# Four partition blocks of a lag table computed by TensorE in place, instead of one block spread by ScalarE's copies

**Profiler page.** How to read it: one execution, slowest core, us unless ns; L and a number is a source line. 1 busy time by engine, 2 the same in 40 slices (tenths; PEclk the granted TensorE clock), 3 DMA queues, 4 the chain that set the end, 5 groups by cost and what they waited for, 6 DMA issues and landing times.

```text
span 1481.8 us, 28178 instructions
## 1 busy us (share of the span) xinstructions
PE 1423.3 (96%) x10882; PEld 1323.7 (89%) x10882; DVE 1138.1 (77%) x2260; ACT 776.3 (52%) x1583; POOL 370.9 (25%) x414
## 2 busy tenths in 40 slices
PE   7899999998999999998899999899999999999998
PEld 6678998877889988797798999899999999999997
DVE  4776986778678899877645999577778688888886
ACT  6775886752455555665552201344343466565654
POOL 6610001003300000001000022588987323212220
PEclk9999999999999999999999999999999999999999
DMA  7305554550569999552354588999999898888983
GB/s 254 97 22 183 175 173 146 195 171 18 176 234 314 327 333 335 176 173 85 109 180 144 183 326 317 334 319 353 345 363 355 314 329 311 310 316 316 323 314 139
DMA packets 97698, 355.07 MB, mean 240 GB/s; under 512 B 10896, under 2 KB 10896, under 8 KB 97440
## 3 DMA queue, kind: packets, MB, share of 16 engines
q1 hardware_dynamic: 67824, 245.50, 48.2%
q0 software_dynamic: 21968, 80.51, 15.4%
q10 hardware_dynamic: 7776, 27.27, 5.1%
HBM read 352.19 MB, written 1.05 MB: 238 GB/s over the span
## 4 chain that ended last, share of the span: by engine, by line
PE 74%; DVE 10%; DMA 8%; ACT 5%; issue 2%; POOL 1%; ACTq 0%; DVEq 0%; POOLq 0%
PE ps L611 72%; DMA arena<-in_peer_v 5%; DVE w_lo L1313 3%; DVE arena L1313 3%; ACT arena L2201 2%; ACT w_hi L2204 2%; DVE arena L1319 2%; DMA arena<-in_u_rows,arena 1%; DMA arena<-in_peer_u 1%; DVE arena L1316 1%; POOL arena L3118 1%; PE ps L817 1%; ACT arena L2204 1%; PE ps L944 0%; DVE act_hi_lo L1313 0%
## 5 line engine op out<-in xcount | busy, mean ns | idle before, releaser
L1313 DVE TENSOR_TENSOR w_lo<-arena,w_hi 128x512 fp32r<-128x512 f32 x680 | 456.4, 688 | 178.3 <-ACT w_hi L2204 174.1
L611 PE MATMUL ps<-act_hi_lo,w_hi 128*128 128x256 f32 (+1 forms) x2496 | 562.1, 316 | 8.0 <-DVE act_hi_lo L1319 2.5
L2204 ACT ACTIVATE w_hi<-arena 128x512 fp32r<-128x512 f32 x680 | 417.9, 625 | 288.9 <-PE ps L611 226.9
L611 PE MATMUL ps<-arena 128*128 128x184 f32 (+10 forms) x4874 | 495.7, 283 | 23.6 <-issue 5.5
L611 PEld LDWEIGHTS ps<-arena 128*128 128x128 f32 (+2 forms) x4874 | 469.0, 167 | 46.2 <-issue 19.9
L611 PE MATMUL ps<-act_hi_lo,w_lo 128*128 128x184 f32 (+1 forms) x1760 | 461.1, 262 | 0.0
L611 PEld LDWEIGHTS ps<-act_hi_lo,w_hi 128*128 128x128 f32 x2496 | 422.4, 191 | 16.0 <-issue 6.9
L611 PEld LDWEIGHTS ps<-act_hi_lo,w_lo 128*128 128x128 f32 x1760 | 337.5, 192 | 0.0
L611 PE MATMUL ps<-w_hi,act_hi_lo 128*128 128x512 f32 (+2 forms) x960 | 302.4, 389 | 11.1 <-DVE w_lo L1313 5.0
L1313 DVE TENSOR_TENSOR arena<-arena 128x512 f32<-128x512 f32 (+13 forms) x291 | 183.8, 638 | 68.8 <-ACT arena L2201 60.7
L611 PEld LDWEIGHTS ps<-w_hi,act_hi_lo 128*128 128x128 f32 x960 | 179.3, 188 | 54.8 <-issue 15.6
(11 more groups left out here) (103 smaller groups left out, 686.4 us busy)
## 6 DMA issues: line engine op xcount, KB each, us to landing
arena<-in_w_ff SPq DMA_DIRECT2D x128, 512.0 KB, 4.2
arena<-in_peer_u SPq DMA_DIRECT2D x128, 512.0 KB, 5.7
arena<-in_peer_v SPq DMA_DIRECT2D x128, 512.0 KB, 6.0
arena<-in_w_ada ACTq DMA_DIRECT2D x48, 512.0 KB, 5.1
arena<-in_w_glu SPq DMA_DIRECT2D x16, 512.0 KB, 3.9
arena<-in_peer_wq SPq DMA_DIRECT2D x16, 512.0 KB, 3.5
arena<-in_w_in SPq DMA_DIRECT2D x12, 512.0 KB, 4.4
arena<-in_w_conv SPq DMA_DIRECT2D x12, 512.0 KB, 4.0
```

The costliest lines, as they stand in the source:

```text
L611: return e.matmul(o, l, r, start=start, stop=stop)
L1313: return e.tensor_tensor(o, a, b, op)
L2204: return e.activation(o, a, ACT.Copy)
```

**Timings so far.**

| | us |
|---|---|
| median of three runs (lowest to highest) | 1484.22 (1482.87 to 1484.61) |
| the profiled execution's own time | 1484.22 |
| its span in the trace | 1481.8 |
| TensorE matmul busy (PE) | 1423.3 (96%) |
| TensorE weight load busy (PEld, overlaps PE) | 1323.7 (89%) |
| VectorE busy (DVE) | 1138.1 (77%) |
| ScalarE busy (ACT) | 776.3 (52%) |
| GpSimd busy (POOL) | 370.9 (25%) |
| chain that ended last | PE 74%, DVE 10%, DMA 8%, ACT 5% |
| granted TensorE clock, mean of the execution | 0.992 |

**Computes.**

```python
def s5_mixer(h, lam_re, lam_im, log_dt, b_re, b_im, c_re, c_im, d_skip, w_glu):
    lam = lax.complex(lam_re, lam_im)
    dt = jnp.exp(log_dt)[:, None]
    a_bar = jnp.exp(lam * dt)
    b_bar = ((a_bar - 1.0) / lam)[..., None] * lax.complex(b_re, b_im)
    cmat = lax.complex(c_re, c_im)
    ...
    bu = jnp.einsum('gpi,lbgi->lbgp', b_bar, uc)        # S5_GROUPS = 64 groups of 16 features
    _, hs = lax.associative_scan(combine, (a_el, bu), axis=0)
    hs = hs + a_pow[:, None] * state[None]
    y = jnp.einsum('gop,lbgp->lbgo', cmat, hs).real     # 64 complex states in a group
    ...
    y = y + d_skip * u
    val, gate = jnp.split(jax.nn.gelu(y) @ w_glu, 2, axis=-1)
    return val * jax.nn.sigmoid(gate)

def sq_relu_mlp(h, w1, w2):
    return jnp.square(jax.nn.relu(h @ w1)) @ w2
```

**Change tried.** Before, for each of two banks, 32 matmuls make 16 products of 32 x 128 (all four lags), four pairs side by side on the four blocks of 32 partitions, and ScalarE's 16 copies bring each of them to the four row blocks of `M_own`, onto other partitions and shifted along the row. Now each pair's product is made four times, once on each block of 32 partitions and at the row position where it belongs, with 128, 96, 64 and 32 columns. Banks 6 and 7 are taken in turn four times each, each time for four pairs; ScalarE copies four times from each filling, from a partition block to the same partitions. TensorE's part takes 32 steps of the generator instead of 8, with eight matmuls in each as before; ScalarE's part stays at 32 copies of the same sizes in 32 steps.

```diff
@@ -946,16 +946,16 @@
                     yield
                 for _ in range(8 if r < 3 else 0):
                     yield
-            for k in range(2):
-                bk = 6 + k
+            for k in range(8):
+                bk = 6 + k % 2
                 bank[bk].take(e, "s5 own", k)
-                for c in range(4):
+                for n in range(4):
+                    p = 4 * k + n
                     for ri in range(2):
-                        for q in range(4):
-                            p = 16 * k + 4 * q + c
-                            ins = mm(pb(bk, 4, 128)[32 * q:32 * q + 32, c, :], masked_b[:, p, ri, :],
-                                     M_out[:, p, ri, :], ri == 0, ri == 1)
-                    if c == 3:
+                        for jj in range(4):
+                            ins = mm(pb(bk, 4, 128)[32 * jj:32 * jj + 32, n, 32 * jj:128], masked_b[:, p, ri, :],
+                                     M_out[:, p, ri, 0:128 - 32 * jj], ri == 0, ri == 1)
+                    if n == 3:
                         ins.then_inc(*mm_done("s5 own", k))
                     yield
 
@@ -1748,8 +1748,7 @@
             for _ in range(18):
                 yield
             e.wait_ge(*tab_v["skip", 1])
-            e.wait_ge(*bank[6]["s5 own", 0])
-            e.wait_ge(*bank[7]["s5 own", 1])
+            e.wait_ge(*bank[7]["s5 own", 7])
             for jj in range(4):
                 rows = slice(32 * jj, 32 * jj + 32)
                 for h in range(2):
@@ -2591,16 +2590,15 @@
             yield
             yield
             yield
-            for k in range(2):
-                bk = 6 + k
+            for k in range(8):
+                bk = 6 + k % 2
                 e.wait_ge(*mm_done["s5 own", k])
-                for q in range(4):
-                    for jj in range(4):
-                        ins = copy(M_own[32 * jj:32 * jj + 32, 16 * k + 4 * q:16 * k + 4 * q + 4, 32 * jj:128],
-                                   pb(bk, 4, 128)[32 * q:32 * q + 32, :, 0:128 - 32 * jj])
-                        if (q, jj) == (3, 3):
-                            ins.then_inc(bank[bk].sem, 1)
-                        yield
+                for jj in range(4):
+                    rows = slice(32 * jj, 32 * jj + 32)
+                    ins = copy(M_own[rows, 4 * k:4 * k + 4, 32 * jj:128], pb(bk, 4, 128)[rows, :, 32 * jj:128])
+                    if jj == 3:
+                        ins.then_inc(bank[bk].sem, 1)
+                    yield
             for _ in range(14):
                 yield
             for b in range(2):
```

**Effect.** Slower: a run takes 1.4% more time than it did.

The kernel became slower: 1507.47 us median of four runs (1504.83 to 1508.09) against 1483.99 us (1482.87 to 1484.61), 23.5 us more. The ratio on record is 1.0141 with a 95% interval of 1.0119 to 1.0163; it agrees with all 32 executions of the changed kernel (mean 1504.7 us) and not with the medians of these four (1.0158). By it the change costs about 21 us (0.0141 x 1484), 18 to 24 us by the interval. 1500.5 us was forecast, with 1504.5 us as the upper end.

The account below looks back on a forecast made before the run. TensorE was taken to set the pace: 32 steps at 0.70 us make 22.4 us, 16.2 more than the old eight's 6.2, nothing coming off; 1484.2 + 16.2 gives about 1500.5 us, 8 times in 10 between 1496.5 and 1504.5.

Parts of the forecast that it names:

- Matmuls added between the weight chunks lengthen the chain almost one for one: Feed-forward layer, where TensorE sets the pace: added matmuls lengthen the kernel almost fully, 16.2 us more; chance of slower 0.94.
- the forecast's main argument against itself: Added TensorE steps run while later chunks would have waited for weights or VectorE; end stays about 1484 us, chance 0.04.
- The bank handshake adds little: Refilled banks: TensorE refills eight steps later, copies due within four; ScalarE's eight waits coincide with weight-place waits; no time added.
- A step should fall to 0.65 to 0.77 us, with 80 columns on average instead of 128; I take 0.70: TensorE's table steps between feed-forward chunks: from about 0.77 us each to 0.70; 32 make 22.4 us against 6.2 before.
- one price for the whole step: Each TensorE table step of eight matmuls, change-over to other shapes and back included, was priced at 0.70 us.

**Why the direction was right and the time beyond the range.**

The main cause of the slower time is what the forecast named: TensorE makes the table's products in 32 steps instead of eight, between feed-forward chunks at which TensorE is already the engine that sets the pace. From the tables' last transpose to the S5 layer's first matmul the trace has 106.2 us before and 125.0 us after, 18.8 us more. With 24 such steps added to the old kernel on TensorE alone, every other engine's program as before, the same stretch took 125.6 us.

- **"Matmuls added between the weight chunks lengthen the chain almost one for one": right.** Matmuls cover the whole stretch but 1.3 us before and 1.4 us after, so the new steps found no idle time to run in, as the forecast's main argument against itself had it. In the feed-forward layer's second half ScalarE waited for TensorE, 24.1 of 60 us after and 12.8 before, and TensorE waited for no engine after.
- **"The bank handshake adds little": right.** The kernel that had the 24 added steps without any refilled bank or ScalarE wait was not shorter in that stretch (125.6 against 125.0 us).
- **"A step should fall to 0.65 to 0.77 us, with 80 columns on average instead of 128; I take 0.70": the step that failed.** It took the cost from the mean width, and the pace of narrow matmuls from a place where all four strips are narrow (17 ns a record). The 17 ns were covered time divided by records, not the pace of a strip. The strips run side by side, and the widest still has 128 columns. Steps stand 2.17 us apart where they stood 2.20, so the whole saving was about 0.02 us; in the feed-forward layer's second half, where 25 of the 32 steps lie, a step costs 0.78 us (2.14 from step to step, less 1.36 for the chunk). 24 more steps at 0.78 us are 18.7 us, against the measured 18.8; 0.70 us for all 32 had given 16.2, 2.6 us too little. Two runs show the mechanism. With the 128-column strip alone, a quarter of the matmuls, the stretch stayed at 125.0 us; with all the matmuls, each only 32 columns wide, it fell to 116.3 us.
- **The forecast had one price for the whole step.** By an estimate from the runs it has two parts. Four records on the widest strip, 0.11 us each, make 0.44 us, and the change of form from 128 to 32 weight columns and back is put at the other 0.34 us. So of the 18.8 us some 10.6 are streaming and some 8.2 are change-overs. With the four pairs of a bank made in one step, eight change-overs instead of 32, the stretch fell to 118.3 us and the kernel took 1496.00 us, ratio 1.0075 to the old one.
- **The range was too narrow at the top.** The wrong price alone does not leave it: 18.8 us on 1484.0 give 1502.8 us, inside the forecast range. The median of the four runs was 1507.47 us, and where the other 4.7 us arose no trace shows. The execution whose trace is read here had a span of 1499.8 us; as times on record stand about 2 us above spans (1484.22 above 1481.8 for the old kernel), it took about 1502 us by estimate and lay inside the range too. The executions of the changed kernel scatter from 1497.89 to 1509.12 us (32 of them, median 1504.75), and ten later ones of the old kernel from 1481.65 to 1492.97, where the three on which the range rested lay within 1.7 us. So it was in part chance that the four runs lay 3 us beyond the range; the median of the 32 lies 0.25 us beyond it. The ratio of 1.0141 (1.0119 to 1.0163) means 17.7 to 24.2 us more and so holds the 18.8 us, as does that of the old kernel with 24 steps added, 1.0112 (1.0070 to 1.0154).

What becomes of the delay behind the stretch can be followed in the two traces by the first transposes before the expert layer and the last matmuls of the kernel. Before:

```profile
L1134 PE MATMUL ps<-arena x6: 272/272/273, 853.8 to 931.7; 128*128 128x128 f32 x6
L1222 PE MATMUL ps<-arena x16: 272/421/447, 1474.6 to 1478.2; 128*128 128x128 f32 x16
```

and after:

```profile
L1134 PE MATMUL ps<-arena x6: 272/273/328, 873.1 to 950.5; 128*128 128x128 f32 x6
L1222 PE MATMUL ps<-arena x16: 272/395/448, 1490.5 to 1494.1; 128*128 128x128 f32 x16
```

The lead of the old kernel is 19.2 us at the S5 layer's first matmul, 16.9 us at the last of the transposes behind that layer (L655, at 431.8 us before and 448.7 after), 19.3 us at 854 us and 15.9 us at the last matmuls, and the spans differ by 18.0 us. Part of that wandering goes with the granted clock, which fell in other places (it is the third figure from the end of these rows). In the old kernel's S5 layer:

```profile
340.00:350.00 10.00, 8.39 (x348) 8.12 (x348) 7.97 (x8) 0.60 (x1) 3.81 (x2) 0.83 0.02 5
```

and in the new kernel, in that layer (19 us later) and in the attention behind it:

```profile
359.00:369.00 10.00, 7.60 (x359) 7.00 (x355) 9.72 (x11) 2.38 (x4) 3.79 (x2) 1.00 0.02 5
...
700.00:710.00 10.00, 9.05 (x67) 8.49 (x67) 3.43 (x11) 5.31 (x11) 0.72 (x1) 0.83 0.34 105
```

A mean of 0.83 in ten microseconds is a mix of 2.4 and 1.2 GHz and takes 1.7 us of full clock out of them. In the ten microseconds before the first of these rows matmuls had covered only 7.20 us. Whether the 2 us between the traced 18.8 and the 20.9 of the ratio are more than scatter was not settled; the interval does not ask for it, and against the ten later executions of the old kernel (mean 1486.0 us) the mean of the 32 of the new one (1504.7 us) is 18.8 us more.

**What to carry to other kernels.**

Price small matmuls that share the array side by side by the widest of them, not by their sum or their mean: cutting the narrow ones saved nothing here. Spreading the same columns evenly over the strips should save something, but no run tried it. Price a change from full to narrow weights and back by itself (about 0.34 us here) and make few of them, by putting as many narrow matmuls as possible behind one another, while watching what the single steps had covered. And where TensorE sets the pace, what is added to its stream lengthens the kernel (18.7 us of added steps, a stretch 18.8 us longer), while ScalarE's copies, as many as before, added nothing. A range for the time of a kernel needs its scatter: three executions within 1.7 us said nothing of the 11 us over which the changed kernel's 32 spread.

**What the runs showed of the hardware.**

The four strips of 32 weight columns run side by side: a step with one strip of 128 moving columns and a step with strips of 128, 96, 64 and 32 both come 2.14 to 2.17 us after the one before, chunk included. In the mixed step the 32-column strip's last record begins within 0.14 us, the 128-column strip's at 0.35 us. The Trainium skill, "TensorEngine Tiling (Array Packing)", section Tiling Modes, says in its key properties that tiles operate independently; these runs agree.

Going from the 128-column weights to the 32-column ones and back cost an estimated 0.32 to 0.34 us each time, with 16 records in between or with 64 (a group of 64 records cost 2.08 us, of which 16 records on its widest strip at 0.11 us make 1.76; a step of 16 records cost 0.78 us, of which four make 0.44). The same section of the Trainium skill says that a change of tiling mode drains TensorE; the trace fits that without proving it, with about 0.2 us from the start of a step's last 128-column record to the next chunk's first matmul, where records on one strip follow each other 0.11 us apart.
